# VectorE makes the low parts of all weights, two units ahead of TensorE, and GpSimd makes none

## What was changed

GpSimd's program is removed. VectorE makes the low part of unit u + 2 right behind the instruction with which it has read the result of unit u, or, where it doesn't read single units, at a place in its order that the diff names.

```diff
+LOWER_AHEAD = 2
...
-    def split_lo_program(self, pool):
-
-        def lower(u, place):
-            pool.wait_ge(self.w_hi_ready, u + 1)
-            raw, split = place % RAW_SLOTS, place % SPLIT_SLOTS
-            pool.tensor_tensor(self.w_lo[:, split, :], self.w_raw[:, raw, :],
-                               self.w_hi[:, split, :].bitcast(F32), ALU.subtract).then_inc(self.w_lo_ready, 1)
...
+    def split_lo(self, u, place):
+
+        dve = self.nc.vector
+        if isinstance(u, int) and u >= self.units:
+            return
+        dve.wait_ge(self.w_hi_ready, u + 1)
+        raw, split = place % RAW_SLOTS, place % SPLIT_SLOTS
+        dve.tensor_tensor(self.w_lo[:, split, :], self.w_raw[:, raw, :],
+                          self.w_hi[:, split, :].bitcast(F32), ALU.subtract).then_inc(self.w_lo_ready, 1)
+
+    def lower_ahead(self, u, place):
+
+        self.split_lo(u + LOWER_AHEAD, place + LOWER_AHEAD)
...
@@ Ffn.vector, gated
             own(dve, dve.tensor_tensor(gate_row, gate_bank, c.rstd[:], ALU.mult), self.gate_scaled, f + (self.done + 1))
+            c.lower_ahead(f * 2 + self.u0, self.u0 + 2 * j)
             dve.wait_ge(c.units_done, f * 2 + (self.u0 + 2))
...
             own(dve, dve.tensor_tensor(up_row, up_bank, c.rstd[:], ALU.mult), self.up_scaled, f + (self.done + 1))
+            c.lower_ahead(f * 2 + (self.u0 + 1), self.u0 + 2 * j + 1)
@@ Ffn.vector, down projection
         for m in range(DT):
+            for n in range(DOWN_UNITS):
+                u = self.u0 + 2 * FT + m * DOWN_UNITS + n
+                c.lower_ahead(u, u)
             self.next.vector_update(m, ...)
@@ Out.vector (output projections of mix, xattn, ab, swa)
         for m in range(DT):
+            c.lower_ahead(self.u0 + m, self.u0 + m)
             self.next.vector_update(m, ...)
@@ Mix.vector, CrossAttention.vector, DiffPool.vector, WindowAttention.vector: in take(name, ...)
             dve.wait_ge(c.units_done, self.unit(name) + 1)
             turns.read.own(dve, dve.tensor_tensor(out, turns.bank(name), c.rstd[:], ALU.mult))
+            c.lower_ahead(self.unit(name), self.unit(name))
@@ Mix.vector
         for g in range(4):
             gate_sum(g)
+        low("v0")
         prepare(0)
+        for g in range(1, 4):
+            low(f"v{g}")
@@ CrossAttention.vector
+        for t in range(DT):
+            c.lower_ahead(self.unit(f"v{t}"), self.unit(f"v{t}"))
         dve.wait_ge(c.units_done, self.unit("v7") + 1)
@@ DiffPool.vector
+        low("v0")
+        low("v1")
         dve.wait_ge(self.lam_exp, 1)
...
         stats(0)
         knorm(0)
+        low("v2")
+        low("v3")
@@ WindowAttention.vector
         take("q0", self.q[:, 0, :])
+        c.lower_ahead(self.unit("v"), self.unit("v"))
@@ block_program
-        @block.gpsimd
-        def _(pool):
-            c.split_lo_program(pool)
...
                 norms[0].vector_split(m)
+                if m % 2 == 1 and m // 2 < LOWER_AHEAD:
+                    c.split_lo(m // 2, m // 2)
```

More of the change, by code:

```diff
@@ L830, in take, with low @@
             self.turn_read.own(dve, dve.tensor_tensor(out, self.turn_bank(name)[0:width, :], other, ALU.mult))
+            c.lower_ahead(self.unit(name), self.unit(name))
+        def low(name):
+            c.lower_ahead(self.unit(name), self.unit(name))
         def lower(i, tile, row):
@@ L1607, in take @@
             turns.read.own(dve, dve.tensor_tensor(out, turns.bank(name), c.rstd[:], ALU.mult))
+            low(name)
         def stats(h):
```

## The computation

```python
def first_block(x, mem, ...):
    x = x + 0.5 * swiglu(rms_norm(x, ffn1_norm), w_gate, w_up, w_down)        # D_FF 2816
    x = x + token_mixing(rms_norm(x, mix_norm), w_in, ...)                    # chunked gated linear attention + conv
    x = x + memory_cross_attention(rms_norm(x, xattn_norm), rms_norm(mem, mem_norm), ...)
    x = x + 0.5 * swiglu(rms_norm(x, ffn2_norm), ...)
    return rms_norm(x, final_norm)
def second_block(x, ...):
    x = diff_pool_layer(x, ...);  x = conv_glu_ffn(x, ...)                    # differential attention + pooling
    x = swa_layer(x, ...);        x = conv_glu_ffn(x, ...)                    # sliding window attention
    return x
```

## Where the time went without the edit

| | |
|---|---|
| median of three runs | 2378.81 us |
| the profiled execution's own time (span) | 2377.1 us |
| TensorE matmuls busy | 2262.9 us (95%) |
| VectorE / ScalarE / GpSimd busy | 971.0 (41%) / 849.1 (36%) / 907.6 us (38%) |
| ab stage, 1258 to 1456 us | TensorE 173.10, VectorE 121.81 us busy of 198, clock 0.87 |
| swa stage, 1838 to 2011 us | TensorE 154.43, VectorE 133.50 us busy of 173, clock 0.90 |
| ffn1 stage, 12 to 434 us | TensorE 409.47, VectorE 110.27 us busy of 422, clock 0.97 |
| chain of waits | TensorE 73%, issue 14%, GpSimd 6%, VectorE 6% |

### One profiled run, no edit

How to read it: one execution, slowest core, us unless ns; L and a number is a source line. 1 busy time by engine, 2 the same in 40 slices (tenths; PEclk the granted TensorE clock), 3 DMA queues, 4 the chain that set the end, 5 groups by cost and what they waited for, 6 DMA issues and landing times.

```text
span 2377.1 us, 29369 instructions
## 1 busy us (share of the span) xinstructions
PE 2262.9 (95%) x10442; PEld 1834.0 (77%) x10442; DVE 971.0 (41%) x1453; ACT 849.1 (36%) x1252; POOL 907.6 (38%) x383
## 2 busy tenths in 40 slices
PE   6999999999999999999979889999999879999998
PEld 5888887788787788888856668888888768888886
DVE  3222222454524522221234665555322985555421
ACT  4232222523433332222233534444322553444421
POOL 3444444332362344444422124444544104444442
PEclk8999999999999999999979879999999889999999
DMA  4333333122342233333322112333333103233332
GB/s 145 101 90 104 98 98 104 62 72 63 98 133 71 71 98 97 94 101 98 106 82 63 36 40 88 94 98 96 106 100 127 40 19 89 89 98 96 97 107 71
DMA packets 58687, 210.26 MB, mean 88 GB/s; under 512 B 6641, under 2 KB 7409, under 8 KB 58225
## 3 DMA queue, kind: packets, MB, share of 16 engines
q1 hardware_dynamic: 55584, 199.98, 27.4%
q10 hardware_dynamic: 3024, 9.19, 1.0%
HBM read 207.05 MB, written 2.10 MB: 88 GB/s over the span
## 4 chain that ended last, share of the span: by engine, by line
PE 73%; issue 14%; POOL 6%; DVE 6%; ACT 1%; POOLq 0%; ACTq 0%; DVEq 0%
PE psum L196 22%; PE psum L197 22%; PE psum L198 21%; POOL w_lo L170 6%; PE psum L214 1%; PE psum L216 1%; PE psum L215 1%; DVE swa_s L2019 1%; PE psum L1068 1%; PE psum L1093 1%; PE psum L652 1%; DVE swa_s L2037 1%; DVE swa_most L2025 0%; PE psum L648 0%; DVE swa_p_turned L2046 0%
## 5 line engine op out<-in xcount | busy, mean ns | idle before, releaser
L170 POOL TENSOR_TENSOR w_lo<-w_raw,w_hi 128x1024 fp32r<-128x1024 f32 x379 | 907.4, 2401 | 1445.2 <-ACT w_hi L158 1444.9
L196 PE MATMUL psum<-x_hi,w_hi 128*128 128x512 f32 x1808 | 724.7, 401 | 43.9 <-DVE x_lo L249 17.0
L197 PE MATMUL psum<-x_lo,w_hi 128*128 128x512 f32 x1808 | 716.4, 396 | 0.0
L198 PE MATMUL psum<-x_hi,w_lo 128*128 128x512 f32 x1808 | 715.7, 396 | 0.0
L158 ACT ACTIVATE w_hi<-w_raw 128x1024 fp32r<-128x1024 f32 x379 | 394.6, 1054 | 635.1 <-PE psum L198 596.5
L196 PEld LDWEIGHTS psum<-x_hi,w_hi 128*128 128x128 f32 x1808 | 346.8, 192 | 128.2 <-DVE x_lo L249 21.0
L198 PEld LDWEIGHTS psum<-x_hi,w_lo 128*128 128x128 f32 x1808 | 346.3, 192 | 75.1
L197 PEld LDWEIGHTS psum<-x_lo,w_hi 128*128 128x128 f32 x1808 | 347.1, 192 | 71.7 <-issue 0.2
L236 DVE SCALAR_TENSOR_TENSOR x<-psum,x 128x512 f32<-128x512 f32 x64 | 44.3, 692 | 396.4 <-PE psum L198 396.4
L249 DVE SCALAR_TENSOR_TENSOR x_lo<-x,columns,x_hi 128x512 fp32r<-128x512 f32 x64 | 118.3, 1849 | 69.4 <-ACT x_hi L267 69.4
L198 PE MATMUL psum<-ffn_hidden_hi,w_lo 128*128 128x512 f32 x352 | 138.7, 394 | 0.0
(11 more groups left out here) (286 smaller groups left out, 2621.3 us busy)
## 6 DMA issues: line engine op xcount, KB each, us to landing
w_raw<-in_stream SPq DMA_DIRECT2D x379, 512.0 KB, 3.6
swa_bias<-in_swa_bias ACTq DMA_DIRECT2D x1, 2048.0 KB, 8.6
out<-x ACTq DMA_DIRECT2D x8, 256.0 KB, 2.8
ab_bias<-in_ab_bias ACTq DMA_DIRECT2D x1, 1792.0 KB, 7.5
x<-in_x_in SPq DMA_DIRECT2D x4, 256.0 KB, 5.2
x<-in_x_in ACTq DMA_DIRECT2D x4, 256.0 KB, 6.6
xattn_mem<-in_mem ACTq DMA_DIRECT2D x1, 1024.0 KB, 5.0
mix_k_turned<-in_gate_w ACTq DMA_DIRECT2D x1, 256.0 KB, 3.5
```

The source lines that it names most:

```text
L170: pool.tensor_tensor(self.w_lo[:, split, :], self.w_raw[:, raw, :], self.w_hi[:, split, :].bitcast(F32), ALU.subtract).then_inc(self.w_lo_ ...
L196: pe.matmul(out, w_hi, hi[:, k0 + j, :], start=first and j == order[0], stop=False)
L197: pe.matmul(out, w_hi, lo[:, k0 + j, :], start=False, stop=False)
L198: mm = pe.matmul(out, w_lo, hi[:, k0 + j, :], start=False, stop=last and j == order[-1])
```

## A guess before measuring

The prediction took TensorE to bound the kernel and summed its terms as 12 + 9 + 9 + 6 + 10 - 15 = 31 us slower. It forecast 2408 us, range 2386 to 2432.

## Timing with the edit

The kernel now needs 1.9% more time.

The changed kernel took 2426.84 us, the median of four runs (2423.35 to 2429.78), beside 2382.38 us before, now the median of four runs too: a ratio of 1.0192 with a 95% interval of 1.0174 to 1.0209, about 45 us slower. The profiled execution's span is 2421.6 us.

A forecast was written before the change was run, and what follows sets the result against it.

The forecast's parts named there:

- The gated loops hide it: Glu loop: two new low parts of 1.25 us fit 3.1 us of VectorE idle per pair, 0.6 us left, TensorE not held.
- At each gated stage's start the third unit waits 3 us: FFN stage starts: low part waits for rstd copy, first row and itself, about 3 us after TensorE's spread; 12 us in all.
- 9 us in mix, 9 in xattn, 6 at the starts of ab and swa: Low parts stand behind memsets and scans in mix, a reduction and eight splits in xattn; ab and swa starts cost 6 us.
- In the attention of ab and swa 20 us of work, half of it in idle time: 10 us: Attention of ab and swa, VectorE the chain: 16 low parts of 1.25 us add 20 us, half in idle time, 10 us lost.
- 15 us are given back where VectorE no longer shares with GpSimd: Attention stages and boundaries: VectorE instructions shorten without GpSimd, mostly beside a busy TensorE; 15 us gained.
- The rival to the slowdown: Splits' 70 us of stalls behind GpSimd on the path, stage starts hide low parts: 2360 us; faster by over 0.5% given 0.07.

## Review

### Why the prediction was right, and which of its terms were not

The change made VectorE, in place of GpSimd, compute the low part w_lo of each weight unit, and it put it behind other VectorE work. It cost 1.92%, 45 us of 2380. The main cause is delay of TensorE at two kinds of place, and they were removed one after the other. Moving one low part at each of the eight stage starts ahead of the copy of rstd brought the kernel from 1.0192 to 1.0071 of the time before (29 us). Cutting VectorE's low parts from 1.225 to 0.225 us as well, places unchanged, brought it to 0.9985 (20 us), and so, nearly, did giving the low parts of ab and swa alone back to GpSimd (0.9989). The prediction named both places and had the direction: its sum was 31 us, it forecast 2408 us, 29 more than before, and the range to 2432 held the 2426.84.

Its sum had no term for TensorE's clock, and the clock is over a third of the loss. Every execution has its time and the share of full speed that TensorE was granted; the share not granted, times the time, estimates what was lost to half clock. It is 85 us in the kernel before (mean of 20 executions beside the experiments, clock 0.961 to 0.967) and 102 in the changed one (mean of four, 0.957 to 0.960). Between executions of one kernel the time moves by 0.8 us for each us lost so, which makes it a fair price. In us above the kernel before as it ran beside them, means, good to about 2 us:

| | total | without the clock | lost to half clock |
|---|---|---|---|
| the change | 46 | 29 | 17 |
| early starts: low part of each stage's third unit ahead of the copy of rstd | 17 | 10 | 7 |
| GpSimd makes the low parts of ab and swa | 16 | 13 | 3 |
| early starts, and GpSimd makes the low parts of ab and swa | -1 | 1 | -3 |
| early starts, and VectorE makes 64 of 1024 columns | -3 | -4 | 0 |
| low part of swa's third unit alone early | 43 | 24 | 19 |

So the prediction's 31 us stand beside 29 us of delay, and 17 us of clock were left out. Term by term:

- **"The gated loops hide it: two low parts of 1.25 us meet 3.1 us of idle time, 0.6 are left."** Right. A low part took 1.225 us, 0.7 us of idle time were left, and a pair of units still took 10.8 us.
- **"At each gated stage's start the third unit waits 3 us, 4 x 3 = 12 us."** Right: 3.08 us, four times. Not in the sum was the clock: behind three of the four gaps TensorE ran at 1.2 GHz for a while, 1.7 us more each time.
- **"9 us in mix, 9 in xattn, 6 at the starts of ab and swa."** Too much. The gaps are 1.35, 1.30, 2.08 and 2.40 us; mix lost 2.4 us more later in the stage, xattn 0.2. The prediction took the memsets, scans and splits ahead of a low part at full length. In xattn the eight splits, 4.1 us, stand behind the third unit's low part and not ahead of it; only the reduction, 3.6 us, is ahead. And TensorE had reason to wait there in the kernel before too, for VectorE's first read of PSUM: from the spread of rstd to the next matmul were 4.9 us in mix and 5.6 in xattn anyway. A new delay beside an old wait costs only what sticks out. With the gated stages the prediction has 36 us here. Moving the low parts of the starts took away 19 us of delay, the 19.5 us of the eight gaps, and 10 us of lost clock.
- **"In the attention of ab and swa 20 us of work, half of it in idle time: 10 us."** Right for the delay, too low for the time. With GpSimd making the low parts of these two stages the kernel with early starts became 0.82% faster, 20 us: by the table some 9 us of delay and 10 of lost clock. In the trace with early starts, the clock taken out, the two stages stand 10.3 us above the kernel before. VectorE was already the chain there, 97 us busy of 106 in swa's attention. Shortening all low parts gave 20 us too, 13 to 14 of them delay.
- **"15 us are given back where VectorE no longer shares with GpSimd."** Too much. With all but 0.2 us of each low part gone and GpSimd silent, the kernel was only 0.15% (4 us, 0 to 7) faster than before. The prediction read the mechanism rightly: the activation split fell from 1.849 to 0.752 us in its 64 calls. But 70 us less on VectorE there lay nearly all beside a busy TensorE. Where TensorE waits for these splits, up to the first stage's third unit, the stretch was 3 to 7 us shorter in every run without GpSimd there, and 5 us longer than before in the run in which both engines made every low part. Most of that is the clock: 13.7 us at half clock before, 0 to 6.8 in the runs without GpSimd.

So without the clock 36 was too high by 17, 15 too high by 11, and 10 too low by 3 or 4 if all low parts are counted. These errors nearly cancel, and the sum of 31 beside 29 us is luck in its size. The clock's 17 us, put at nothing, then made the 45; the range was wide enough for them, with 5 us to spare.

The rival to the slowdown, that the 70 us of stalls behind GpSimd were on the path and the time would fall to 2360 us, is ruled out by the same 0.15%.

The clock's share isn't explained in full. Three gaps of the gated stages make 5 us of the 17. In the profiled execution swa lost 22.7 us, of which some 8 came from the clock at its start: 24 us at 0.51 lose 11.8 us, where the trace of the kernel before has half clock for 6.8 us, 3.4 lost. With the 2.4 us wait ahead of it taken away it was still 0.57 over these 24 us, and 0.57 again with all starts early and 64 columns, where swa's start had no wait for a low part either; with all starts early and whole low parts it was 0.93. What decides it stays open. Nor is it shown which microseconds of ab's and swa's attention are lost to what step; only that they follow the length of the low parts.

### What to carry to other kernels

Work moved to an engine with 59% idle time cost 1.9%, because the price was set at eight stage starts and in two of eight stages, and because TensorE also ran longer at half clock (17 of 45 us): look at what stands ahead of the moved instruction in the new engine's order at every start of a stage, and put it into a wait that the engine has anyway. In a stage where the receiving engine is the chain, the moved work costs what finds no idle time there, and the clock may add as much; leave it on the idle engine. Early starts plus GpSimd for 42 of 379 units came back to 0.9989 (0.9973 to 1.0004), as fast as the kernel before and no faster. And count what is freed only where some other engine waited for it.

### What the runs showed of the hardware

- VectorE and GpSimd get in each other's way by kind of operand. Beside GpSimd's low parts, VectorE instructions with two SBUF inputs became longer: x_lo 1.849 instead of 0.752 us on average (19 of its 64 calls took 0.75 us, the others 2.2 to 2.7), the low part 2.4 to 2.6 instead of 1.23, and the four-column maximum 2.04 instead of 0.16 us once. A scaling of 256 columns by a scalar in xattn went from 0.750 to 0.354 us on average when GpSimd fell silent. Reads of one PSUM operand kept 0.69 us with and without. The Trainium skill, "SBUF — State Buffer", section "SBUF: two separate sides", calls this an exclusive lock between a VectorE instruction with two SBUF inputs and a GpSimd one that reads SBUF: the one that starts first has it for its whole instruction, and the other waits and doesn't slow down in proportion. The trace of the run with both engines making every low part agrees. GpSimd's first low part began at 1704.06 us and needs 2.4, until 1706.46; VectorE's, begun at 1705.09, ended at 1707.53, 1.07 us behind that, close to its own length.
- A stop of TensorE of 3 us cost more than its length at three of four places: its clock was at 0.72 over the 6 us behind one of them, 1.00 without the stop. At the kernel's start the same works in favour of the change. The windows of the kernel before and of the changed one, over about the same first matmuls:

```profile
17.00:40.00 23.00, 18.49 (x54) 13.34 (x53) 9.26 (x11) 11.48 (x15) 9.48 (x4) 0.70 0.26 77
```

```profile
17.00:36.00 19.00, 13.62 (x59) 10.22 (x57) 9.20 (x14) 11.11 (x15) 0.00 (x0) 1.00 0.09 28
```

  The clock was 0.70 where TensorE had to wait for long splits, and 1.00 where the splits were short. It isn't always 1.00 there: three other runs with short splits had half clock for 3.4 to 6.8 us in this stretch, the kernel before for 13.7.
